# Turned value products in the global attention, and the window softmax spread over GpSimd, ScalarE and VectorE, in a two-branch encoder layer

### What does this kernel compute?

```python
def reference(x, c, w_ada, ...):          # per batch element: x (2048, 1024)
    shift, scale, gate = split(silu(c) @ w_ada + b_ada, 3)
    h = rms_norm(x, g_pre) * (1 + scale) + shift
    qa, ka, va, ga, qb, kb, vb, gb = split(h @ w_in)  # 8 query and 2 key/value heads of 64 in each branch
    qa, ka = axial_rope(rms_norm(qa)), axial_rope(rms_norm(ka))
    # branch A: every query sees all 2048 keys
    oa = softmax(qa @ ka.T * 64 ** -0.5) @ va * silu(ga)
    # branch B: every 128-query block sees 3 blocks of keys, with a bias table and a sink logit
    s = where(abs(rel) <= 128, qb @ kb.T * 64 ** -0.5 + bias, -1e30)
    m = maximum(max(s), sink)
    e = exp(s - m)
    ob = (e / (sum(e) + exp(sink - m))) @ vb * silu(gb)
    y = concatenate([oa, ob]) @ w_out
    return x + gate * rms_norm(y, g_post)
```

### Which lines change?

- A's products are turned: the exponentials (128 keys by 128 queries) are the weights, and V with a column of ones behind it (65 columns) is what streams. An iteration has 8 such products in place of 4; the result has queries on the partitions, and the 65th column is the sum. VectorE takes the reciprocal of 8 columns, multiplies out of PSUM into float32 `On`, and TensorE transposes `On` back in four float32 transposes (`atr`, through bank 6) before the gate is multiplied.
- The second score product of A in a step is issued between the two value products; in steps 7 and 0 of each 8, `work` goes before the value products.
- B's softmax: GpSimd computes maximum minus score for each head (`pool_b_shift`), ScalarE takes the plain exponential of two heads in one instruction in every second step, VectorE sums four heads at once (`tensor_reduce`); GpSimd normalises in four instructions with a scalar per partition in place of one with a broadcast operand.
- Of the six first loads of `x` for the residual, two are issued at block 14 and four after block 15 (before: four at block 13, two at block 14).

```diff
         QB = bf16v(o_QB, 4096).rearrange("p (k t) -> p k t", k=4)
         KB = bf16v(o_KB, 1024)
-        V = bf16v(o_V, 2048).rearrange("p (b d) -> p b d", b=16)
+
+        V66 = bf16v(o_V, 2112).rearrange("p (s d) -> p s d", s=64)
         BT = f32v(o_BT, 3072).rearrange("p (h j) -> p h j", h=8)
...
 
         PT = [bf16v(o_A + i * 512, 512).rearrange("p (u q) -> p u q", u=2) for i in range(4)]
-        Os = f32v(o_A + 2048, 512)
-        Rs = f32v(o_A + 2560, 512)
+        On = f32v(o_A + 2048, 512)
+        ident_f = f32v(o_A + 2560, 128)
         etmp = [f32v(o_A + 3072 + i * 512, 512) for i in range(2)]
...
                 place(m0 + 6, ("gb", 2, 0))
             else:
+                work[m0 + 6].append(("atr", G - 1, 0, 0))
                 work[m0 + 7].append(("bpv", G - 1, 0, 0))
...
         gates = [job for job in feats if job[0] in ("ga", "gb")]
         gate_number = {job: k for k, job in enumerate(gates)}
-        in_bank6 = [w[0:3] for ws in work for w in ws if w[3] == 0] + [("bpv", NT - 1, 0)]
+        in_bank6 = [w[0:3] for ws in work for w in ws if w[3] == 0] + [("atr", 15, 0), ("bpv", NT - 1, 0)]
         order6 = {job: k for k, job in enumerate(in_bank6)}
...
                     e.wait_ge(s_fev, number[("ga", 2, 3)] + 1)
                     e.dma_start(out=grow, in_=bgate_d).then_inc(d_bgate, 16)
-                if n == 13:
-                    e.wait_ge(s_f, number[("ga", 3, 1)] + 1)
-                    for tb in range(4):
+                if n == 14:
+                    e.wait_ge(s_f, number[("ga", 3, 0)] + 1)
+                    for tb in range(2):
                         sp_xr(e, tb)
-                if n == 14:
-                    e.wait_ge(s_f, number[("ga", 3, 2)] + 1)
-                    for tb in range(4, NXR):
-                        sp_xr(e, tb)
+            e.wait_ge(s_f, number[("ga", 3, 2)] + 1)
+            for tb in range(2, NXR):
+                sp_xr(e, tb)
             for tb in range(NT - 1):
...
                 if i < 3:
                     e.dma_start(out=wslot[SLOT_GA[i]], in_=wcol_v[5 + i]).then_inc(d_slot[SLOT_GA[i]], 16)
-            for n in range(NT):
-                for hb in range(2):
-                    pool_b_norm(e, n, hb)
...
+            for m in range(nM + 3):
+                q = (m - 6) // 4
+                if m >= 6 and m % 4 == 2:
+                    pool_b_norm(e, q // 2, q % 2)
+                if m < nM:
+                    pool_b_shift(e, m // 8, m % 8)
+                if m >= 6 and m % 4 == 2:
+                    pool_late_loads(e, q // 2, q % 2)
+
...
-            e.tensor_tensor(out=P4[hb][:, :, jsl], in0=s4[hb][:, :, jsl], in1=den[:, i0:i0 + 4].unsqueeze(2).broadcast_to([128, 4, 128 * (c1 - c0)]),
-                            op=ALU.mult).then_inc(s_bn, 1)
+            for h in range(4):
+                e.tensor_scalar(out=P4[hb][:, h, jsl], in0=s4[hb][:, h, jsl], scalar1=den[:, i0 + h:i0 + h + 1], scalar2=1.0,
+                                op0=ALU.mult, op1=ALU.mult).then_inc(s_bn, 1)
+
+        def pool_b_shift(e, n, h):
+            c0, c1 = keys(n)
+            t = s4[h // 4][:, h % 4, 128 * c0:128 * c1]
+            e.wait_ge(s_ttr, 8 * n + h + 1)
+            e.tensor_scalar(out=t, in0=t, scalar1=-1.0, scalar2=nm[:, 8 * n + h:8 * n + h + 1], op0=ALU.mult, op1=ALU.add).then_inc(s_bsh, 1)
 
...
             pe_a_qk(e, 1)
             for m in range(nM):
+                seam = m % 8 in (7, 0)
                 if m + 1 < nM:
                     pe_a_qk(e, 2 * m + 2)
+                pe_b_qk(e, m // 8, m % 8)
+                if seam:
+                    pe_work(e, m)
+                else:
+                    pe_a_pv(e, 2 * m)
+                if m + 1 < nM:
                     pe_a_qk(e, 2 * m + 3)
-                pe_b_qk(e, m // 8, m % 8)
-                pe_a_pv(e, 2 * m)
+                if seam:
+                    pe_a_pv(e, 2 * m)
                 pe_a_pv(e, 2 * m + 1)
-                for k, a, b, part in work[m]:
...
+                if not seam:
+                    pe_work(e, m)
             for ch in range(8):
...
             for tb in range(NT):
                 pe_out(e, tb)
+                if tb == 1:
+                    pe_a_tr(e, 15)
                 if tb == 3:
                     pe_b_pv(e, NT - 1)
+
+        def pe_work(e, m):
+            for k, a, b, part in work[m]:
+                if k == "bpv":
+                    pe_b_pv(e, a)
+                elif k == "atr":
+                    pe_a_tr(e, a)
+                elif k == "g1":
+                    pe_gate(e, a)
+                elif k == "g2":
+                    pe_gate_bcast(e, a)
+                else:
+                    pe_feat(e, k, a, b, part)
 
...
             g = i // NT
             pt = PT[i % 4]
-            st, sp_ = (kb == 0), (kb == NT - 1)
             if i == 0:
                 e.wait_ge(s_rt, n_rt(12))
                 e.wait_ge(s_vev, 8)
-            if kb == 0 and g >= 1:
-                e.wait_ge(s_apc, 2 * g)
             e.wait_ge(s_exp, i + 1)
-            e.matmul(bank(OB1, lo), V[:, kb, 0:64], pt[:, 0, :], start=st, stop=sp_)
-            e.matmul(bank(OB1, hi), V[:, kb, 64:128], pt[:, 1, :], start=st, stop=sp_)
-            e.matmul(bank(OB2, lo), ones_bf, pt[:, 0, :], start=st, stop=sp_)
-            e.matmul(bank(OB2, hi), ones_bf, pt[:, 1, :], start=st, stop=sp_).then_inc(s_pv, 1)
+            for u in range(2):
+                if kb == 0 and g >= 1:
+                    e.wait_ge(s_apc, 2 * g - 1 + u)
+                for t in range(4):
+                    mm = e.matmul(bank(OB[u])[:, 66 * t:66 * t + 65], pt[:, u, 128 * t:128 * t + 128], V66[:, 4 * kb + u, 0:65],
+                                  start=(kb == 0 and t == 0), stop=(kb == NT - 1 and t == 3))
+            mm.then_inc(s_pv, 1)
+
+        def pe_a_tr(e, g):
+            pe_wait_bank6(e, ("atr", g, 0))
+            if g == 0:
+                e.wait_ge(s_init, 7)
+            e.wait_ge(s_apc, 2 * g + 2)
+            for t in range(4):
+                mm = e.transpose(bank(6)[:, 128 * t:128 * t + 128], On[:, 128 * t:128 * t + 128], ident_f)
+            mm.then_inc(s_atr, 1)
 
...
             for c in range(c0, c1):
                 for u, parts in ((0, lo), (1, hi)):
-                    mm = e.matmul(bank(6, parts), V[:, n - 1 + c, 128 + 64 * u:192 + 64 * u], pt[:, :, u, :, c, :], start=(c == c0), stop=(c == c1 - 1))
+                    mm = e.matmul(bank(6, parts), V66[:, 4 * (n - 1 + c) + 2 + u, 0:64], pt[:, :, u, :, c, :], start=(c == c0), stop=(c == c1 - 1))
             mm.then_inc(s_bpv, 1)
...
             b0 = out_bank(tb)
             if tb % 4 == 0:
-                e.wait_ge(s_ap, 6 * (13 + tb // 4))
+                e.wait_ge(s_ap, 13 + tb // 4)
             e.wait_ge(s_bo, tb + 1)
...
                     act_a_exp(e, 2 * m)
                     act_a_exp(e, 2 * m + 1)
-                if 1 <= m <= nM:
-                    act_b_exp(e, (m - 1) // 8, (m - 1) % 8)
+                if m >= 2 and m % 2 == 0:
+                    act_b_exp(e, (m - 2) // 2)
                 for k, a, b, part in (work[m - 2] if m >= 2 else ()):
...
         def act_v(e, i):
             e.wait_ge(s_v, i + 1)
-            e.activation(out=V[:, 2 * i:2 * i + 2, :], in_=bank(7).rearrange("p (b d) -> p b d", b=2), func=AF.Copy).then_inc(s_vev, 1)
+            e.activation(out=V66[:, 8 * i:8 * i + 8, 0:64], in_=bank(7).rearrange("p (s d) -> p s d", s=8), func=AF.Copy).then_inc(s_vev, 1)
 
...
             e.activation(out=etmp[g % 2], in_=xg[g % 2], func=AF.Tanh, scale=0.5).then_inc(s_tanh, 1)
 
-        def act_b_exp(e, n, h):
+        def act_b_exp(e, p):
+            n, j = p // 4, p % 4
             c0, c1 = keys(n)
-            jsl = slice(128 * c0, 128 * c1)
-            t = s4[h // 4][:, h % 4, jsl]
-            e.wait_ge(s_ttr, 8 * n + h + 1)
-            e.activation(out=t, in_=t, func=AF.Exp, scale=-1.0, bias=nm[:, 8 * n + h:8 * n + h + 1], accum_out=den[:, 8 * n + h:8 * n + h + 1]).then_inc(s_bex, 1)
-            if h % 4 == 3:
-                i0 = 8 * n + h - 3
-                e.wait_ge(s_bts, 2 * n + h // 4 + 1)
+            t = s4[j // 2][:, 2 * (j % 2):2 * (j % 2) + 2, 128 * c0:128 * c1]
+            if j % 2 == 1:
+                i0 = 8 * n + 4 * (j // 2)
+                e.wait_ge(s_bts, p // 2 + 1)
                 e.activation(out=es[:, i0:i0 + 4], in_=es[:, i0:i0 + 4], func=AF.Exp).then_inc(s_bes, 1)
+            e.wait_ge(s_bsh, 2 * p + 2)
+            e.activation(out=t, in_=t, func=AF.Exp).then_inc(s_bex, 1)
 
 
         def dve_program(e):
-            e.memset(ones_bf, 1.0).then_inc(s_init, 1)
-            e.memset(ones_f, 1.0).then_inc(s_init, 1)
+            e.memset(V66.rearrange("p (b u) d -> p b u d", u=4)[:, :, 0:2, 64:65], 1.0).then_inc(s_init, 1)
             e.memset(ss1, 0.0).then_inc(s_init, 1)
...
                 if m < nM:
                     dve_b_scores(e, G, k8)
-                if m < nM and k8 == 7:
```

(94 more changed lines are left out.)

### What does the profiler show before the change?

One profiled execution on the slowest core, in us unless ns is written; L12 is line 12 of the kernel. 1 busy time (PEld: TensorE's weight loads), 2 busy tenths in 40 slices (PEclk: granted clock), 3 DMA queues, 4 the chain that ended last, 5 costly groups with the idle time before them and its releaser, 6 DMA issues.

```text
span 572.5 us, 10598 instructions; the slowest of 8 cores (564.9 to 572.5 us)
## 1 busy us (share of the span) xinstructions
PE 479.7 (84%) x3014; PEld 192.7 (34%) x3014; DVE 378.9 (66%) x718; ACT 416.9 (73%) x736; POOL 165.2 (29%) x118
## 2 busy tenths in 40 slices
PE   0145599789899999898999898999988988799994
PEld 0042165344233333333333333333333322334441
DVE  0446367873047777878777887786888737649876
ACT  1302555244599999999999999999999869964443
POOL 1520997455003123112312211311321223420000
PEclk9999689899899999999999999999999979999998
DMA  7999887435501211211331212131117484998983
GB/s 116 204 150 232 193 200 182 135 108 84 97 0 29 57 29 29 57 28 29 66 38 27 54 32 29 29 54 31 29 29 129 59 108 56 237 170 236 281 300 147
DMA packets 77867, 58.69 MB, mean 103 GB/s; under 512 B 55138, under 2 KB 69234, under 8 KB 77044
## 3 DMA queue, kind: packets, MB, share of 16 engines
q1 hardware_dynamic: 67060, 36.42, 26.8%
q0 software_dynamic: 10752, 21.60, 21.3%
HBM read 48.12 MB, written 10.50 MB: 102 GB/s over the span
## 4 chain that ended last, share of the span: by engine, by line
PE 44%; DMA 17%; ACT 12%; issue 12%; DVE 7%; POOL 6%; SPq 1%; ACTq 0%; DVEq 0%; POOLq 0%
PE psum L690 10%; PE psum L744 10%; ACT big L848 8%; PE psum L642 7%; PE psum L656 6%; PE psum L658 5%; DMA big<-x 4%; DMA scr<-row 4%; DMA big<-big 4%; DMA big<-w_ada 4%; ACT big L862 3%; PE psum L624 2%; PE psum L718 2%; DVE big L1080 2%; POOL big L466 1%
## 5 line engine op out<-in xcount | busy, mean ns | idle before, releaser
L848 ACT ACTIVATE big<-psum 128x1024 bf16<-128x1024 f32 x256 | 248.2, 1027 | 16.8 <-PE psum L643 14.2
L490 POOL TENSOR_TENSOR big<-big 128x1536 bf16<-128x1536 f32 (+1 forms) x32 | 84.7, 2648 | 241.3 <-DVE big L1094 241.3
L1080 DVE CUSTOM_DVE_ANT_0 big<-psum,big 128x384 f32<-128x384 f32 (+1 forms) x128 | 75.2, 587 | 50.7 <-PE psum L718 49.2
L656 PE MATMUL psum<-big 128*64 128x512 bf16 x256 | 100.4, 392 | 5.0 <-DVE big L1026 2.6
L642 PE MATMUL psum<-big 64*128 64x512 bf16 x256 | 84.9, 383 | 21.4 <-ACT big L848 20.5
L657 PE MATMUL psum<-big 128*64 128x512 bf16 x256 | 100.8, 394 | 0.0
L659 PE MATMUL psum<-big 128*64 128x512 bf16 x256 | 97.8, 382 | 0.0
L658 PE MATMUL psum<-big 128*64 128x512 bf16 x256 | 97.8, 382 | 0.0
L690 PE MATMUL psum<-big 128*128 128x512 bf16 x352 | 92.1, 384 | 0.0
L643 PE MATMUL psum<-big 64*128 64x512 bf16 x256 | 86.0, 387 | 0.0
L862 ACT ACTIVATE big<-big 128x384 f32<-128x384 f32 (+1 forms) x128 | 78.3, 612 | 6.4 <-DVE big L1080 5.9
(11 more groups left out here) (117 smaller groups left out, 674.3 us busy)
## 6 DMA issues: line engine op xcount, KB each, us to landing
big<-x SPq DMA_DIRECT2D x24, 512.0 KB, 7.1
out<-big SPq DMA_DIRECT2D x15, 512.0 KB, 3.2
big<-w_ada POOLq DMA_DIRECT2D x6, 1024.0 KB, 11.5
big<-x POOLq DMA_DIRECT2D x8, 512.0 KB, 9.5
big<-w_col POOLq DMA_DIRECT2D x13, 256.0 KB, 9.4
big<-big SPq DMA_DIRECT2D x80, 32.0 KB, 3.6
scr<-row POOLq DMA_DIRECT2D x1, 2048.0 KB, 24.9
big<-w_out POOLq DMA_DIRECT2D x8, 256.0 KB, 7.0
```

What stands on the lines that cost most here:

```text
L490: e.tensor_tensor(out=P4[hb][:, :, jsl], in0=s4[hb][:, :, jsl], in1=den[:, i0:i0 + 4].unsqueeze(2).broadcast_to([128, 4, 128 * (c1 - c0)]) ...
L656: e.matmul(bank(OB1, lo), V[:, kb, 0:64], pt[:, 0, :], start=st, stop=sp_)
L848: e.activation(out=PT[i % 4], in_=psum[:, sL:sL + 2, :], func=AF.Exp, scale=0.125).then_inc(s_exp, 1)
L1080: e.tensor_tensor_reduce(out=s4[hb][:, h % 4, jsl], in0=bank(7)[:, 0:128 * (c1 - c0)], in1=BT[:, h, jsl], scale=-0.125, scalar=nsink[:, h: ...
```

### How fast was the old version?

| | before |
|---|---|
| time, median of 3 runs | 573.49 us (573.38 to 575.0) |
| profiled execution: its own time, span of its slowest core | 574.08 us, 572.5 us |
| busy in the span: PE, VectorE, ScalarE, GpSimd | 84%, 66%, 73%, 29% |
| exponentials of A (L848) | 256, from 149.0 to 505.8 us, 248.2 us busy |
| exponentials of B (L862) | 128, 78.3 us busy |
| output projection (L744) | 508.9 to 564.6 us |
| share of the chain that ended last | PE 44%, DMA 17%, ACT 12%, issue 12%, DVE 7%, POOL 6% |

### What was expected?

The prediction took ScalarE to set the pace of the 128 loop steps, at about 2.65 us each. Sum: 573.5 - 29 (ScalarE) + 3 (late x loads) = about 547 us, range 532 to 565; faster 0.83, same 0.05, slower 0.12.

### What happened to the run time?

Run time went up by 5.9%.

The changed kernel took 612.78 us in the median (603.55 to 633.78, 4 runs) against 573.43 us (4 runs); the ratio is 1.0592, 95% interval 1.0468 to 1.0716: slower by about 34 us, where 547 us was forecast.

The account below looks back on a forecast made before the run.

Parts of the forecast that it names:

- ScalarE loses 29 us on the path: Loop, ScalarE: B's new exponentials were to save 0.23 us a step, 29 us in all, on the path.
- 0.72 was estimated: Loop, ScalarE: B's new exponential of 768 elements put at 0.72 us in place of 1.18 us for two old ones.
- VectorE gains 32 sums and has room, being busy 38.8 of 50 us: Loop, VectorE: loses 60.5 us of reciprocals and two copies a group, gains 32 sums of 1536 elements; not full.
- TensorE has room, about 2.1 us of work a step: Loop, TensorE: a step's work put at about 2.1 us, against about 2.65 us a step on ScalarE.
- The turned products cost 29 ns each if weight loads stay hidden: Loop, TensorE: 16 turned matmuls a step at about 0.5 us, in place of 0.86 us for four 512-column slots.
- The way to a slower kernel that the prediction named: Loop, TensorE: unhidden weight loads make 16 turned matmuls cost 1.6 us, a step about 2.85, time about 599; slower given 0.12.
- Its base of 2.65 us: Loop: the present time of a step, set by ScalarE, read in the stretch from 300 to 350 us.
- Longer hand-overs from VectorE through GpSimd to ScalarE could also leave gaps, near 560 us: Loop: longer hand-overs between these engines could leave gaps, for a time near 560 us; no chance of its own given.
- The four late x loads cost 3 us: End of the kernel, DMA 0.79 busy: four x loads that came earlier now fall there, charged 3 us.

### Why was the prediction wrong?

The main cause of the slowdown is VectorE's new sum over four heads of B: one instruction of 1.74 us, 32 times, which VectorE takes up ahead of the next head's scores. With the sum cut to 32 of 384 columns a head, the kernel took 554.4 us (0.962 of the kernel before) in place of 612.8 (1.059): the difference of the ratios, 0.097 of 573 us, is 56 us, for 45 us less work on VectorE (53.6 to 8.8 us). On the core that ended last there is a second, smaller cause: in two steps B's product with V, which the change puts ahead of A's second score product, waited for a transposing DMA that took up to 16.9 us to land (3.7 in the median), and ScalarE idled 16.3 us for it. The prediction has no term for that.

1. *ScalarE loses 29 us on the path.* The size was right: its busy time fell by 27.7 us (416.9 to 389.2), and the new exponential of two heads takes 0.75 us to the start of the next instruction (304.53 to 305.28 us in the trace of the changed kernel) where 0.72 was estimated. But ScalarE could not use it: its idle time ahead of exponentials rose from 23.2 to 84.0 us.

2. *VectorE gains 32 sums and has room, being busy 38.8 of 50 us.* This is the step that failed: the sums were put at nothing because VectorE had room. The room was there (31.2 of 50 us busy after), but an average share doesn't say whether a long instruction stands ahead of a short one that others wait for. The sum and its followers kept the scores from 322.1 to 324.7 us; the next score product of B, one PSUM bank for all, waited 1.12 us, and ScalarE idled 1.08 us behind it and 0.74 us more for the shift on GpSimd. With the same sums in two instructions of 0.91 us, in steps of their own, the kernel took 0.987 of the time before, though VectorE then worked 58.2 us on them. The Trainium skill has, in Perfetto Trace Analysis, section Optimizing Scalar/DVE Operations: where Scalar or Vector isn't saturated but causes bubbles elsewhere, breaking up instructions may help; these runs agree, with 41 us (1.059 less 0.987, of 573 us). The Trainium skill's page VectorE: DVE Perf Modes, section The perf-mode tier table, gives `tensor_reduce` the 1x mode alone; the trace has 1743 ns for 1536 elements, 1.13 ns each, and no run here compares modes.

3. *TensorE has room, about 2.1 us of work a step.* Wrong for three steps of four, in the direction that hid a gain. 2.1 us was an average over steps with and without a projection. In the kernel before, a step with one was full, as its timeline shows: from one projection (L690) to the next 2.65 us, with matmul after matmul between.

```profile
307.76 1.04 PE L690 MATMUL psum<-big 128*128 128x512 bf16 x4
...
308.73 0.39 PE L642 MATMUL psum<-big 64*128 64x512 bf16 x1
...
308.96 0.38 PE L642 MATMUL psum<-big 64*128 64x512 bf16 x1
...
309.18 0.32 PE L718 MATMUL psum<-big 64*128 64x384 bf16 x1
...
309.43 0.40 PE L656 MATMUL psum<-big 128*64 128x512 bf16 x1
...
310.41 1.04 PE L690 MATMUL psum<-big 128*128 128x512 bf16 x4
```

   So TensorE probably set the pace there together with ScalarE, and A's part of the change (turned products, new order on TensorE, late loads, which weren't tested one by one) was worth something by itself: with B's softmax left as it was, the kernel took 556.9 us, 0.966 of the time before, and ScalarE's idle time ahead of exponentials fell from 23.2 to 9.0 us. B's new softmax on the old products took 628.9 us, 1.092: with B's score product behind both of A's, ScalarE idled 13.5 us ahead of A's exponentials and 85.0 us ahead of B's (50.3 for GpSimd, 34.7 for VectorE).

4. *The turned products cost 29 ns each if weight loads stay hidden.* They do: eight of them run from 302.45 us to the next matmul's start at 302.70, 31 ns each. The way to a slower kernel that the prediction named (0.1 us each, 599 us) didn't happen; the time came near it for another reason. (Its base of 2.65 us is a step with a projection; over the whole loop a step took 2.80 us, 256 exponentials of A from 149.0 to 505.8 us.)

5. *Longer hand-overs from VectorE through GpSimd to ScalarE could leave gaps, near 560 us.* The right neighbourhood, mis-sized: it put ScalarE's gaps some 13 us above the forecast, where the idle time ahead of exponentials grew by 60.8 us; and most of that (67.3 of 84.0 us) comes through TensorE, which was left out; 16.3 us of that are the two waits for the DMA. Issuing B's score product behind A's didn't help (623.7 us, 1.083): then ScalarE waits 35.1 us for GpSimd and TensorE 28.6 us for VectorE to empty a bank.

6. *The four late x loads cost 3 us.* From the start of the last exponential of A to the end it was 66.7 us, and is 69.8; with the same late loads and B's softmax left as it was, it was 67.9 (555.4 - 487.5). The size was right; how much of it the loads cost isn't shown.

What stays partly open: even with the sum cut short, B's new softmax brings nothing to the kernel's time that can be told apart from leaving it as it was (0.962 against 0.966, intervals that overlap), although ScalarE has less work. The spans of the cores show where a gain went: in each of the four executions with the short sum, six or seven cores ended at 536 to 546 us and one or two at 551 to 554; with B's softmax left as it was, they ended at 544 to 555 in the profiled execution. In that with the short sum it is the two late cores alone (553.0 and 552.6 us) on which ScalarE idles 7.7 us in one stretch, while B's product with V waits 7 us for its transposing DMA, which landed after 16.1 us. So the slowest core hides a gain on the others: the median of the eight cores is 541 us in the one and 549 us in the other. Why that DMA is late on some cores, and what another place for B's product with V would give with the short sum, was not tried. And the order in step 7, where B's product with V goes ahead of A's products, may cost about a per cent: with that step ordered as the others the kernel took 1.048 of the time before, in an interval that overlaps that of the whole change.

### What carries over to other kernels?

Moving work to an engine with a low busy share is free only if no short instruction that others wait for stands behind it in that engine's order: look up, in the step where it will run, what comes next there and who waits for it, and give the new work pieces no longer than that slack. Count an engine's room in its fullest steps, not on the mean. And test a change of two independent parts part by part: here one was worth 3.4%, the other cost more. Where the time is that of the slowest core, compare the cores too: a wait for a late DMA on one of them can hide what a change gave the rest.

### What did the hardware show beyond that?

- TensorE's granted clock was 0.50 (1.2 GHz) from 314 to 317 us in the changed kernel, after it had been idle for 1.58 us and again for 0.50 us in step 7; there B's six products with V took 1.46 us, and 0.84 us in the run with the short sum. It came with the waits and added to them; B's part alone ran at a mean of 1.00 from 200 to 480 us and was the slowest of all.
- An add of 4 elements a partition on VectorE (L1121) took 164 ns at the least and 575 ns in the median of the changed kernel; one that began at 302.72 us, while GpSimd was normalising, ended at 303.30 us, as GpSimd's fourth instruction did (303.29). VectorE's gate instruction, two inputs of 128x512, had a median of 680 ns and a maximum of 2999 ns before, while GpSimd normalised in single instructions of 2648 ns, and a maximum of 830 ns after, where these are 598 ns. The Trainium skill has, in SBUF — State Buffer, section SBUF: two separate sides, one pair of ports that both engines use, held for a whole instruction; these numbers fit that, but no run here was made to show it.
